# Attention mask, rotary transposes, router, row sums and depthwise taps rearranged in a two-layer encoder

## The diff under test

Five things are altered. The mask is added by TensorE: an identity times the mask, both in the float32r type, goes into the score banks first and the scores accumulate on it (the masked value becomes -2^100); VectorE reads the row maximum from PSUM and ScalarE takes the exponential from PSUM with the scale in the same instruction, so a score bank is held until the exponentials of its pair are done. The transposes of the rotated heads wait for their third of the columns only, and ScalarE rounds two panels of the output projection ahead of V. The router's copies and products are made for the first token tile while the second is being normalised. The row sums of all eight experts come before the fetched rows are transposed, and VectorE writes the last seven experts' row numbers before it treats those rows. Five more taps of VectorE's convolution come before the second gate. The diff is cut to its core; declarations of the new semaphores are left out.

```diff
@@ -120,6 +120,8 @@
         inv_denom = sb("inv_denom", [P, 3, 4], where=attn)
+        mask_r = sb("mask_r", [P, BANK], f32r, where=attn)
+        ident_r = sb("ident_r", [P, P], f32r, where=attn)
         attn.close()
...
@@ -292,6 +296,9 @@
+        def score_rows(s, b, qb):
+            return bank(2 * (s % 2) + b, qb * T, qb * T + T)
+
         def heads_view(ap):
@@ -299,6 +306,9 @@
                 t.unsqueeze(1).broadcast_to([P, n, 32])
+
+        def rows_of(b, n, tt):
+            return psum[:, 4 + b:4 + b + n, :].rearrange("p b (k t) -> p (b k) t", t=T)[:, :, tt * P:tt * P + P]
@@ -534,15 +544,18 @@
                 round_panel(n)
+            act.wait_ge(consts_in, 16)
+            nc.scalar.activation(mask_r[:, :], consts[:, C_MASK:C_MASK + BANK], ACT.Copy).then_inc(mask_ready, 1)
+            nc.scalar.activation(ident_r[:, :], ident, ACT.Copy).then_inc(mask_ready, 1)
+            round_panel(N_WO)
+            round_panel(N_WO + 1)
             for tt in range(TT):
...
                 nc.scalar.activation(v[:, tt, :], bank(4 + tt, 256), ACT.Copy).then_inc(v_ready, 1)
-            round_panel(N_WO)
             for b in (0, 2, 4):
...
                                      ACT.Copy).then_inc(qkT_act, 1)
-            round_panel(N_WO + 1)
             round_panel(N_WO + 2)
@@ -551,19 +564,18 @@
                     act.wait_ge(maxed, s + 1)
-                    if s >= 3:
-                        act.wait_ge(probs_ready, s - 2)
                     for i in range(4):
-                        nc.scalar.activation(probs[:, k, i, :], probs[:, k, i, :], ACT.Exp,
-                                             bias=neg_max[:, k, i:i + 1], accum_out=row_sum[:, k, i:i + 1])
+                        nc.scalar.activation(probs[:, k, i, :], score_rows(s, i // 2, i % 2), ACT.Exp,
+                                             bias=neg_max[:, k, i:i + 1], scale=HD ** -0.5,
+                                             accum_out=row_sum[:, k, i:i + 1])
                     nc.scalar.activation(sink_exp[:, k, :], sink_arg[:, k, :], ACT.Exp).then_inc(exped, 1)
...
                         act.wait_ge(o_psum, j - 1)
-                    nc.scalar.activation(pT[:, j % 2, :, :, :].rearrange("p b k t -> p b (k t)"), psum[:, 4:6, :],
-                                         ACT.Copy).then_inc(pT_act, 1)
+                    nc.scalar.activation(pT[:, j % 2, :, :, :].rearrange("p b k t -> p b (k t)"),
+                                         psum[:, 4:6, :], ACT.Copy).then_inc(pT_act, 1)
                 if s >= 2:
@@ -688,12 +700,14 @@
             round_panel(N_MOE)
+
+            act.wait_ge(router_psum0, 1)
+            for b in (0, 2):
+                nc.scalar.activation(router_x[:, 2 * b:2 * b + 4, 0:P], rows_of(b, 2, 0), ACT.Copy).then_inc(router_in0, 1)
             round_panel(N_MOE + 1)
-
             for b in (0, 2):
                 act.wait_ge(xT_psum, 12 + b + 1)
-                nc.scalar.activation(router_x[:, 2 * b:2 * b + 2, :].rearrange("p k t -> p (k t)"), bank(4 + b),
-                                     ACT.Copy).then_inc(rx_act, 1)
+                nc.scalar.activation(router_x[:, 2 * b:2 * b + 2, P:T], rows_of(b, 1, 1), ACT.Copy).then_inc(rx_act, 1)
@@ -769,27 +783,20 @@
             step(nc.vector.tensor_scalar(neg_sink[:, :], sink[:, :], -1.0, None, ALU.mult))
-            mask = consts[:, C_MASK:C_MASK + 512].unsqueeze(1).broadcast_to([P, 2, 512])
...
                     dve.wait_ge(scores, s + 1)
-                    if s >= 3:
-                        dve.wait_ge(pT_psum, s - 2)
-                    for b in range(2):
-                        nc.vector.scalar_tensor_tensor(
-                            probs[:, k, 2 * b:2 * b + 2, :].rearrange("p q t -> p (q t)"), bank(2 * (s % 2) + b),
-                            HD ** -0.5, mask[:, 0, :], ALU.mult, ALU.add).then_inc(masked, 1)
-                    for b in range(2):
-                        dve.wait_ge(masked, 2 * s + b + 1)
-                        last = nc.vector.reduce_max(row_max[:, k, 2 * b:2 * b + 2], probs[:, k, 2 * b:2 * b + 2, :], AX.X)
+                    last = nc.vector.reduce_max(row_max[:, k, :].rearrange("p (b q) -> p b q", b=2),
+                                                psum[:, 2 * (s % 2):2 * (s % 2) + 2, :].rearrange(
+                                                    "p b (q t) -> p b q t", t=T), AX.X)
                     step(last)
...
                     sinks = lambda t: t[:, first:first + 5:4].unsqueeze(2).broadcast_to([P, 2, 2])
-                    step(nc.vector.scalar_tensor_tensor(by_head(neg_max), by_head(row_max), -1.0, sinks(neg_sink),
+                    step(nc.vector.scalar_tensor_tensor(by_head(neg_max), by_head(row_max), -HD ** -0.5, sinks(neg_sink),
                                                         ALU.mult, ALU.min))
@@ -993,9 +1000,9 @@
             rest_panel(N_PW1 + 7)
-            convolve(11, 13)
+            convolve(11, 18)
             gated(1)
-            convolve(13, TAPS)
+            convolve(18, TAPS)
@@ -1028,8 +1035,7 @@
                 dve.wait_ge(xT_psum, 12 + b + 1)
-                nc.vector.tensor_copy(router_x[:, 2 * b:2 * b + 2, :].rearrange("p k t -> p (k t)"),
-                                      bank(4 + b)).then_inc(rx_dve, 1)
+                nc.vector.tensor_copy(router_x[:, 2 * b:2 * b + 2, P:T], rows_of(b, 1, 1)).then_inc(rx_dve, 1)
             rest_panel(N_MOE + 1)
@@ -1073,9 +1079,9 @@
             step(nc.vector.tensor_tensor(gates[:, :, 1], gates[:, :, 0], gate_exp[:, :], ALU.mult))
-            rest_gathered(0)
             dve.wait_ge(row_psum, EXPERTS)
             row_numbers(1, EXPERTS - 1)
+            rest_gathered(0)
             dve.wait_ge(routed, 1)
@@ -1164,6 +1170,17 @@
+            def router_product(tt):
+
+                if tt == 0:
+                    pe.wait_ge(router_in, 16)
+                    pe.wait_ge(router_in0, 2)
+                for kt in range(KT):
+                    last = nc.tensor.matmul(bank(1, tt * EXPERTS, (tt + 1) * EXPERTS),
+                                            router_x[:, kt, tt * P:tt * P + P], router[:, kt, :],
+                                            start=kt == 0, stop=kt == KT - 1)
+                return last
+
             def transpose_x(r):
@@ -1175,7 +1192,10 @@
                     for kt in range(KT):
-                        put(kt, 0)
+                        last = put(kt, 0)
+                    if r == 3:
+                        last.then_inc(router_psum0, 1)
+                        router_product(0)
                 for b in range(4):
@@ -1209,9 +1229,10 @@
                     wide_panel(N_QKV + 2 * c + half, None, half, (2 * c, 2 * c + 1), x_cols)
-            pe.wait_ge(v_ready, 2)
-            pe.wait_ge(rope_added, 6)
             for b in range(QT // 2):
+                pe.wait_ge(rope_added, 2 * (b // 2) + 2)
+                if b == 4:
+                    pe.wait_ge(v_ready, 2)
                 for j in (2 * b, 2 * b + 1):
@@ -1219,19 +1240,23 @@
             pe.wait_ge(qkT_dve, 2)
+            pe.wait_ge(mask_ready, 2)
...
                     if s >= 2:
-                        pe.wait_ge(masked, 2 * (s - 1))
+                        pe.wait_ge(exped, s - 1)
+                    for b in range(2):
+                        nc.tensor.matmul(bank(2 * (s % 2) + b), ident_r[:, :], mask_r[:, :], start=True,
+                                         stop=False, skip_group_check=True)
                     for b in range(2):
...
                             rows = slice(HD * b, HD * b + HD)
-                            last = nc.tensor.matmul(bank(2 * (s % 2) + b, qb * T, qb * T + T),
+                            last = nc.tensor.matmul(score_rows(s, b, qb),
                                                     qkT[rows, s, qb * P:qb * P + P], qkT[rows, PAIRS + s // 4, :],
-                                                    start=True, stop=True)
+                                                    start=False, stop=True, skip_group_check=True)
                     last.then_inc(scores, 1)
@@ -1258,7 +1283,7 @@
             pe.wait_ge(o_lo, PAIRS)
-            pe.wait_ge(masked, 2 * PAIRS)
+            pe.wait_ge(exped, PAIRS)
             x_tiles = [lambda kk, tt, i=i: x_cols(2 * i + kk, tt) for i in range(4)]
@@ -1455,15 +1480,9 @@
-            pe.wait_ge(router_in, 16)
             pe.wait_ge(rx_act, 2)
             pe.wait_ge(rx_dve, 2)
-            for tt in range(TT):
-                for kt in range(KT):
-                    last = nc.tensor.matmul(bank(1, tt * EXPERTS, (tt + 1) * EXPERTS),
-                                            router_x[:, kt, tt * P:tt * P + P], router[:, kt, :],
-                                            start=kt == 0, stop=kt == KT - 1)
-            last.then_inc(logits_psum, 1)
+            router_product(1).then_inc(logits_psum, 1)
@@ -1487,13 +1506,11 @@
-            for e in range(4):
+            for e in range(EXPERTS):
```

(8 more changed lines are left out.)

## What the kernel has to compute

```python
def windowed_gqa(x, w_qkv, sink, w_o):
    ...
    q = rope(q, cos, sin).reshape(B, nb, BLOCK, N_KV_HEADS, GROUP, HEAD_DIM)
    k = rope(k, cos, sin)
    ...
    s = jnp.einsum('bnqkgd,bnjkd->bnkgqj', q, kb).astype(jnp.float32) * (HEAD_DIM ** -0.5)
    ...
    s = jnp.where(valid[None, :, None, None], s, NEG_INF)
    sk = sink.astype(jnp.float32).reshape(N_KV_HEADS, GROUP)[None, None, :, :, None, None]
    m = jnp.maximum(jnp.max(s, axis=-1, keepdims=True), sk)
    p = jnp.exp(s - m)
    p = p / (jnp.sum(p, axis=-1, keepdims=True) + jnp.exp(sk - m))
    o = jnp.einsum('bnkgqj,bnjkd->bnqkgd', p.astype(vb.dtype), vb)
    return o.reshape(B, S, N_HEADS * HEAD_DIM) @ w_o

def conformer_conv(x, pw1_w, pw1_b, dw_w, dw_b, norm_g, norm_b, pw2_w, pw2_b):
    h = x @ pw1_w + pw1_b
    a, g = jnp.split(h, 2, axis=-1)
    h = a * jax.nn.sigmoid(g)
    # depthwise convolution over tokens, 31 taps, + dw_b
    ...
    h = jax.nn.silu(layer_norm(h, norm_g, norm_b))
    return h @ pw2_w + pw2_b

def moe_swiglu(x, router, w_gate, w_up, w_down):
    ...
    logits = (xt @ router).astype(jnp.float32)
    top_v, top_i = lax.top_k(logits, TOP_K)
    gates = jax.nn.softmax(top_v, axis=-1)
    ...
    for e in range(N_EXPERTS):
        y = y + combine[:, e:e + 1] * swiglu(xt, w_gate[e], w_up[e], w_down[e]).astype(jnp.float32)

# x <- layer_norm(alpha * x + sublayer(x)) after each of the four sub-layers
```

## The kernel as it stood

| quantity | value |
| --- | --- |
| time, median of 3 (lowest to highest) | 1671.63 us (1670.21 to 1671.78) |
| the profiled execution's own time | 1671.32 us |
| its span | 1669.5 us, 19993 instructions |
| TensorE (PE) matmul busy | 1567.6 us (94%) |
| VectorE (DVE) busy | 1174.1 us (70%) |
| ScalarE (ACT) busy | 921.1 us (55%) |
| GpSimd (POOL) busy | 128.6 us (8%) |
| mean granted TensorE clock | 0.968 of full |

### Profiler output for the unedited kernel

One profiled execution on the slowest core, in us unless ns is written; L12 is line 12 of the kernel. 1 busy time (PEld: TensorE's weight loads), 2 busy tenths in 40 slices (PEclk: granted clock), 3 DMA queues, 4 the chain that ended last, 5 costly groups with the idle time before them and its releaser, 6 DMA issues.

```text
span 1669.5 us, 19993 instructions
## 1 busy us (share of the span) xinstructions
PE 1567.6 (94%) x7453; PEld 1267.4 (76%) x7454; DVE 1174.1 (70%) x910; ACT 921.1 (55%) x706; POOL 128.6 (8%) x101
## 2 busy tenths in 40 slices
PE   7789999999878999999997999999999999999993
PEld 6567888879567888888885887887887887887882
DVE  4775444457674887444444888888888888888886
ACT  3635343333243776333434777777777777777772
POOL 1003000002411001000001001001001001001000
PEclk9899999999986999999998999999999999999997
DMA  9337555544534998555554999999999999999992
GB/s 282 113 126 214 183 195 182 178 149 153 160 126 144 374 365 304 199 176 176 191 187 148 361 367 350 362 364 353 373 364 353 379 366 350 373 365 361 363 359 76
DMA packets 190582, 440.94 MB, mean 264 GB/s; under 512 B 11845, under 2 KB 15102, under 8 KB 190529
## 3 DMA queue, kind: packets, MB, share of 16 engines
q1 hardware_dynamic: 182320, 428.79, 73.0%
q0 software_dynamic: 6928, 10.24, 1.9%
q10 hardware_dynamic: 1280, 1.16, 0.3%
HBM read 439.76 MB, written 10.49 MB: 270 GB/s over the span
## 4 chain that ended last, share of the span: by engine, by line
PE 89%; DVE 6%; issue 1%; ACT 1%; POOL 1%; DMA 1%; ACTq 0%; SPq 0%; DVEq 0%; POOLq 0%
PE psum L1111 28%; PE psum L1113 28%; PE psum L1112 28%; PE psum L1292 2%; POOL tap_mats L457 1%; DVE w_lo L729 1%; ACT w_hi L520 1%; PE psum L1426 1%; PE psum L1364 1%; DVE probs L782 1%; DVE row_max L787 1%; DVE stats L832 1%; DMA X<-in_x_dram 0%; DVE X L846 0%; PE psum L1463 0%
## 5 line engine op out<-in xcount | busy, mean ns | idle before, releaser
L729 DVE TENSOR_TENSOR w_lo<-raw,w_hi 128x2048 fp32r<-128x2048 f32 x401 | 918.1, 2295 | 321.2 <-ACT w_hi L520 315.8
L520 ACT ACTIVATE w_hi<-raw 128x2048 fp32r<-128x2048 f32 x401 | 766.9, 1915 | 362.4 <-PE psum L1113 333.3
L1111 PE MATMUL psum<-w_hi,xg_hi 128*128 128x512 f32 x1008 | 405.3, 402 | 11.6 <-issue 9.5
L1113 PE MATMUL psum<-w_hi,xg_lo 128*128 128x512 f32 x1008 | 401.3, 398 | 0.0
L1112 PE MATMUL psum<-w_lo,xg_hi 128*128 128x512 f32 x1008 | 398.7, 396 | 0.0
L1111 PE MATMUL psum<-w_hi,hT_hi 128*128 128x512 f32 x616 | 245.5, 398 | 4.8 <-DVE hT_lo L874 4.8
L1113 PE MATMUL psum<-w_hi,hT_lo 128*128 128x512 f32 x616 | 245.1, 398 | 0.0
L1112 PE MATMUL psum<-w_lo,hT_hi 128*128 128x512 f32 x616 | 244.2, 396 | 0.0
L1111 PEld LDWEIGHTS psum<-w_hi,xg_hi 128*128 128x128 f32 x1008 | 190.3, 189 | 59.9 <-issue 11.7
L1113 PEld LDWEIGHTS psum<-w_hi,xg_lo 128*128 128x128 f32 x1008 | 190.3, 189 | 46.0
L1112 PEld LDWEIGHTS psum<-w_lo,xg_hi 128*128 128x128 f32 x1008 | 190.5, 189 | 44.5
(11 more groups left out here) (173 smaller groups left out, 1000.2 us busy)
## 6 DMA issues: line engine op xcount, KB each, us to landing
raw<-in_moe_w_gate_dram SPq DMA_DIRECT2D x114, 1024.0 KB, 7.3
raw<-in_moe_w_up_dram SPq DMA_DIRECT2D x112, 1024.0 KB, 7.0
raw<-in_moe_w_down_dram SPq DMA_DIRECT2D x112, 1024.0 KB, 7.0
raw<-in_ffn_w_gate_dram SPq DMA_DIRECT2D x14, 1024.0 KB, 5.1
raw<-in_ffn_w_up_dram SPq DMA_DIRECT2D x14, 1024.0 KB, 5.1
raw<-in_ffn_w_down_dram SPq DMA_DIRECT2D x14, 1024.0 KB, 4.8
raw<-in_conv_pw_w_dram SPq DMA_DIRECT2D x12, 1024.0 KB, 5.0
raw<-in_attn_w_qkv_dram SPq DMA_DIRECT2D x5, 1024.0 KB, 13.4
```

Of the source, the lines that this page charges most:

```text
L520: nc.scalar.activation(w_hi[:, n0 % SPLIT, :], raw[:, n0 % RAW, :], ACT.Copy).then_inc(hi_ready, 1)
L729: nc.vector.tensor_tensor(w_lo[:, n0 % SPLIT, :], raw[:, n0 % RAW, :], w_hi[:, n0 % SPLIT, :].bitcast(fp32), ALU.subtract).then_inc(lo_rea ...
L1111: nc.tensor.matmul(o, st[0], mv[0], start=start, stop=False)
L1113: return nc.tensor.matmul(o, st[1], mv[0], start=False, stop=stop)
```

## Measured

The kernel now needs 0.78% less time.

The changed kernel takes 1659.27 us, the median of 4 runs (1656.41 to 1659.53), against 1671.70 us before (1670.21 to 1674.06): 12.4 us less, a ratio of 0.9922 with a 95% interval of 0.9907 to 0.9938. The profiled execution took 1659.53 us; its span is 1657.4 us, 12.1 us less than the 1669.5 us of before.

A forecast was written before the change was run, and what follows sets the result against it. TensorE, 94% busy, was taken to set the end, so time won in its waits counts whole: 4.5 + 4 + 1 + 6.5 = 16 us less, about 1655.5 us, range 1650.5 to 1661.5, faster 0.95.

The forecast's parts named there:

- the two attention steps: Attention: an earlier first exponential ahead of the pair loop, minus 4.5 us, and a shorter pair loop, minus 4 us.
- The stretch ahead of the pair loop: Rotation, transposes and copies before the first exponential: it should start at about 54.9 us instead of 59.37, minus 4.5.
- The pair loop: Attention loop: VectorE loses 1.28 us of masking a pair, 4.16 us becomes 3.6 to 3.7, minus 4 us.
- the danger: Pair loop: held score banks and added products queue TensorE behind ScalarE, 1 us more a pair; 1676 us, slower 0.02.
- ScalarE's limit: Pair loop: ScalarE's 3.6 us a pair, with TensorE's 3.15 + 0.45 us, becomes the limit once VectorE stops masking.
- The convolution: Convolution: only the 1.10 us wait for tap matrices can go, as a less busy VectorE speeds GpSimd; minus 1 us.
- Router, row sums and first expert: Before the experts: half the router's 6.96 us goes under normalisation, 3.55 us of row sums under the fetch; minus 6.5.
- The limit that was named for the fetch: Row fetch: no start before the stored rows land at about 508.85 us, some 4 us before it started.
- The expert loop: Expert loop: it runs at the pace of TensorE, 94% busy, so time won before it should reach the end whole.

## Review

### Why the prediction was right on the whole, and which of its steps missed

The forecast was 1655.5 us, 16 us less than before, within 1650.5 to 1661.5; measured were 1659.27 us, 12.4 us less. The direction was right, and so were the mechanisms of the two attention steps and of the router; the gain came out a quarter smaller than forecast.

**The main cause.** The kernel is faster because four stretches ahead of the expert loop became shorter: three in which a chain of dependent steps sets the time, and the pair loop, where the engine with the most work for a pair sets it. Stage by stage, in profiles cut at the same instructions: 4.1 us between QKV's end and the first exponential (11.40 to 7.33), 3.7 us in the pair loop (29.52 to 25.84), 3.7 us from the second tile's transposes to the logits (9.85 to 6.17), 1.2 us from the row fetch to the first expert (10.32 to 9.08). That is 12.7 us, against 12.4 measured. Undoing the parts one at a time brought each of these stages back by itself: with the mask back on VectorE the pair loop took 29.52 us, with the transposes back behind the whole rotation the first exponential came 3.47 us later, with the router in one piece the logits came after 9.80 us, with the last row sums behind the transposes the first expert came 10.38 us after the fetch. In time these four kernels took 1661.46, 1662.52, 1664.50 and 1661.41 us, against the 1659.27 us of the whole change. Only the third's interval (0.9940 to 0.9968) lies clear of the whole change's (0.9907 to 0.9938), so it is the stages and not the totals that show the single parts. With the attention's part alone in the kernel before, it took 1664.45 us, a ratio of 0.9959 (0.9945 to 0.9973), where 7.8 us of stages make 0.9953.

**The stretch ahead of the pair loop** was forecast at minus 4.5 us and gave 4.1. Of these, 3.5 us belong to the transposes by thirds and the earlier roundings, and 0.6 us to the mask (masking of 1.28 us on VectorE against two products). Transposes and roundings were undone only together, so their shares of the 3.5 us are open. The step held.

**The pair loop** was forecast at minus 4 us: from a mean of 4.16 us a pair on VectorE to 3.6 or 3.7 us on TensorE or ScalarE. From the first exponential to the eighth it gave 3.7 us. That the size fits is in part luck, as the mean hides two kinds of turns. In the steady ones the gain was larger: before, the chain there was VectorE's alone, 4.56 us from one masking (L782) to the next, with the row maximum (L787) and the normalisation (L802) between:

```profile
72.39 1.20 DVE probs L782 x2
73.58 1.20 DVE row_max L787 x2
...
75.75 0.87 DVE probs L802 x3
76.62 0.33 DVE xT_lo L808
76.95 1.20 DVE probs L782 x2
```

Afterwards it is TensorE's alone, 3.77 us: 0.66 us of mask products, where the forecast had 0.45, and 3.11 us of scores, transposes and products with V. From the third exponential to the eighth this won 3.9 us (22.33 to 18.42). Ahead of the third the loop lost 0.2 us (7.19 to 7.42). There the score banks, now held until the exponentials are done, did cost: TensorE waited 2.12 us for the first pair's exponentials before it could begin the third pair, and then ran at half pace (so it did in the kernel before, behind a wait of 4.68 us for VectorE).

```profile
57.10 1.02 PE L1252 MATMUL psum<-mask_r,ident_r 128*128 128x512 f32 x2 [2.12 <-ACT sink_exp L571]
```

In the steady turns the held banks, which the prediction named as the danger, cost nothing: TensorE waited for no engine there, and with the two mask products of each pair left out the loop fell to 3.32 us a pair, ScalarE's limit, forecast at 3.6. So of the 1.24 us that the move could have won (4.56 to 3.32), the mask's new place takes 0.45 us.

**The convolution** was forecast at minus 1 us, from the wait of 1.10 us for the tap matrices. This step missed: the stage took 27.31 us instead of 27.08. The moved taps did what they were to do. GpSimd made the last two tap matrices in 14.1 us in all five profiles with the taps moved, and in 18.1 us in all four without; VectorE was at work for 10.5 us of the 14.1 and for 14.5 us of the 18.1, so that both have the same 3.6 us without it. The wait for the matrices disappeared. But the time was given back behind a longer wait for the rows shifted by DMA. Such waits and the 128 products behind them, in the kernel before, in the changed kernel, in the one with the mask back on VectorE (taps moved) and in the one with the attention's part alone (taps not moved):

```profile
435.59 7.11 PE L1426 MATMUL psum<-shifted,tap_mats 128*32 128x256 f32 x128 [1.35 <-DMA shifted<-glu]
426.53 8.51 PE L1451 MATMUL psum<-shifted,tap_mats 128*32 128x256 f32 x128 [3.21 <-DMA shifted<-glu]
430.07 7.11 PE L1450 MATMUL psum<-shifted,tap_mats 128*32 128x256 f32 x128 [1.37 <-DMA shifted<-glu]
427.55 8.80 PE L1445 MATMUL psum<-shifted,tap_mats 128*32 128x256 f32 x128 [2.29 <-DMA shifted<-glu]
```

In the changed kernel the granted clock was 0.51 in the first 3 us behind the wait (426.5 to 429.5), in the kernel before 1.00. All five profiles with a wait of 2.29 to 3.21 us at this place had a clock of 0.50 or 0.51 behind it, and none of the four with 1.30 to 1.37 us. The one kernel with the taps moved and no such fall was the fastest in this stage, 26.34 us in its one profile, 0.7 us less than without the moved taps. Why the shifted rows came late in some profiles and not in others is open.

**Router, row sums and first expert** were forecast at minus 6.5 us. This is the step that missed most: 3.7 + 1.2 = 4.9 us came. Half of the router's products went under the normalisation, as forecast. The forecast added half of the router's 6.96 us and the whole 3.55 us of the row sums behind the row transposes, 7.0 us together, and took 6.5 for it. The error is in the row sums: their 3.55 us were taken as plain cost on the path, though other things ran beside them. In the changed kernel the transposes of the fetched rows end at 505.62, and the first expert's first product starts 2.71 us later, at 508.32; ScalarE and VectorE are still treating the fetched rows until 506.98, and then 1.34 us pass in which the profile shows no wait for an engine. Before, the sums filled most of that time: they ended 1.85 us behind the treated rows (522.85 for 521.00), and 1.07 us lay between them and the first product. So taking them away there won 2.92 - 1.34 = 1.58 us and not 3.55. Besides, the row transposes now start 4.41 us behind the fetch instead of 4.07, since the sums in front end there. That leaves 1.2 us. The limit that was named for the fetch, the landing of the stored rows at 508.85 us, was not one: the landing moved with the transposes ahead of it (13.5 us behind the second tile's before, 13.1 after), and with the router in one piece all 3.6 us came back. But the fetch now starts 1.5 us behind the landing (499.24 for 497.78) where it started 4.75 us behind, so little more can be won there.

**The expert loop** was forecast to pass the gain on whole. In the first two profiles it did not: 15.6 us ahead at the first expert, 12.0 us at the end. What differs there differs from one execution of the same program to the next, too. At the turn to the fourth expert TensorE waited 1.72 us in the first profile of the kernel before and stayed at full clock; in the changed kernel it waited 2.68 us and then made eight products at half pace:

```profile
1015.98 0.49 PE L1117 MATMUL psum<-w_hi,xg_hi 128*128 128x512 f32 x1 [2.68 <-issue]
1016.30 0.45 PE L1118 MATMUL psum<-w_lo,xg_hi 128*128 128x512 f32 x1
1016.55 0.63 PE L1119 MATMUL psum<-w_hi,xg_lo 128*128 128x512 f32 x1
1016.98 0.63 PE L1117 MATMUL psum<-w_hi,xg_hi 128*128 128x512 f32 x1
```

That turn alone takes the lead from 14.5 to 12.0 us, 1.0 us of it by the longer wait and 1.5 us by the slow products; the first 1.2 us were lost in the first expert, which stayed at 1.2 GHz for 6.5 us instead of 5.1. In a second profile of the unchanged kernel the same turn had a wait of 2.93 us and slow products, and its expert loop took 1121.27 us instead of 1119.31. The seven programs with some or all of the change took 1119.7 to 1122.9 us, so the first two profiles happen to be the shortest and the longest of the nine. Against the second profile of the unchanged kernel the changed one was 13.4 us ahead at the first expert and 11.8 us at the end. The other way round, the first profile of the kernel before had a fall of the clock at the end of its feed-forward stage (244.86 us), which the changed kernel did not have (243.14) and the second profile did not have either (243.03). So the lead of 15.6 us at the first expert held some 2 to 3 us of luck (this fall, and 1.0 us at the end of attention, 9.08 us for 8.05), and the loss behind it was bad luck of like size. So 12 us, and not 15.6, is what the change is worth. The Trainium skill, in "TensorE: Matmul & The Clock Gate", the part on the HAM clock gate, says that one and the same kernel makes a different number of products at the slow clock at its start from run to run. These traces show the like in the middle of a kernel: in the two profiles of the unchanged kernel there were six slow products behind the same wait of 2.37 us, or none. Over all nine profiles the first expert left 1.2 GHz after 3.7 to 8.7 us. Why the wait at the turn was 1.72 us once and 2.05 to 3.16 us in the other eight profiles is open. The profile puts its end down to VectorE's work on a panel in five of the nine, that of 1.72 us among them, and to no engine in four; TensorE began 0.24 us behind that work in the first profile of the kernel before, and 1.21 us behind it in the changed kernel.

### What to carry to other kernels

Moving a step out of the limiting engine of a loop wins only the distance to the next engine in line: sum each engine's work for one turn, with the moved step added where it goes (here 4.56 us on VectorE before, 3.77 on TensorE after, 3.32 on ScalarE behind it). Look at the first turns apart: a mean over all turns hides that they win nothing or lose. Work that stands between two dependent steps costs less than its length when other engines need that time anyway: before counting it as won, see when the next step's other inputs are ready. When a gain of one per cent or less is looked for, compare stages cut at the same instructions in several profiles, because a fall of the clock after one wait moves a stage by 1.4 to 1.8 us, and cut every profile at the same one of two like instructions.

### What the runs showed of the hardware

- After a wait of 2.37 us, the same in every profile, TensorE's granted clock was 0.50 (1.2 GHz) in three profiles and 1.00 (2.4 GHz) in the other six. Such a fall put six products of 512 columns 0.43 us apart instead of 0.23, and the stage took 244.6 to 244.9 us instead of 243.0 to 243.3. At the turn to the fourth expert no slow product came behind waits of 1.72 and 2.05 us, and six to eight behind each of seven waits of 2.31 to 3.16 us. In the convolution the clock fell behind each of five waits of 2.29 to 3.21 us for the shifted rows and behind none of the four of 1.30 to 1.37 us, nor behind one of 2.20 us later in the stage (granted clock 1.00); a fall made 128 products of 256 columns last 8.5 to 8.8 us instead of 7.11.
- An exponential of 128x256 reading PSUM and scaling took 0.47 to 0.50 us, reading SBUF 0.49 to 0.51 us; the four of a pair and the sink's took 2.02 us from PSUM and 2.17 from SBUF. The row maximum of 128x1024 took 1.23 us in one instruction from PSUM, and 1.27 us in two from SBUF.
- GpSimd's two tap matrices took 14.1 us where VectorE was at work for 10.5 us of them, and 18.1 us where it was at work for 14.5: 4 us more of VectorE's work went with 4 us more of GpSimd's time.
- Two mask products of 512 columns in float32r took 0.66 us of TensorE's chain (0.23 us apart), and 0.70 to 1.02 us as the timeline counts them.
